# Last two weight units taken block by block, four weight slots, token-major heads, and gates kept by VectorE

## The diff under test

- Four weight slots instead of two in block 1's FFNs and output projections, in the later FFNs of block 2 and in SGU's down projection (`more_slots`); the unit takes the slot that was used longest ago. Their memory lies where the attention, or the SGU, keeps its own data at other times. Elsewhere it stays at two.
- The last two units of an FFN, an output projection and SGU's down projection run by token block: both units for block 0, then both for block 1.
- In three FFNs of block 2 the first step (the head) is token-major: block 0 is turned, split and multiplied while block 1 is still in its norm; the hidden values are then turned back by TensorE.
- In block 1 the splits of gate units come earlier. VectorE takes each gate's logits with its bias from the bank, and ScalarE takes the sigmoids in two large instructions at the branch's end. The first half of a branch's output is split ahead of its end.
- One drain of all engines after the RWKV output is gone, and some filler counts differ.

```diff
@@ unit, hi
+        oldest = sorted(k.slots, key=lambda i: k.slot_used.get(i, -1))
+        slot = oldest[1 if k.turned else 0]
...
+        k.place.append((slot, k.slot_used.get(slot)))
...
-        if n >= 2:
-            act.wait_ge(*k.s.at(*k.unit_marks[n - 2]))
-        copy_act(act, k.w.hi[:, n % 2, :], k.ring[:, n % RING, :]).then_inc(*k.s.up("w_hi", n))
+        slot, before = k.place[n]
+        if before is not None:
+            act.wait_ge(*k.s.at(*k.unit_marks[before]))
+        copy_act(act, k.slot[slot].hi, k.ring[:, n % RING, :]).then_inc(*k.s.up("w_hi", n))
@@ tails
+def pe_last_two(k, pe, of, srcs, whats, first_mark, ready):
+
+    aps = []
+    for b in range(NB):
+        for n in range(2):
+            if b == 0:
+                aps.append(unit(k, pe, *whats[n], a=2))
+                for m in ready[n]:
+                    pe.wait_ge(*k.s.at(*m))
+            a = pe_block_to_tokens(k, pe, srcs[n], aps[n], b)
+            if n:
+                a.then_inc(*k.s.up("acc", of, b))
+            elif b:
+                a.then_inc(*k.s.up(*first_mark))
+    unit_done(k, *first_mark)
+    unit_done(k, "acc", of, 1)
@@ pe_ffn
-    for j in range(FF):
+    if head:
+        pe_ffn_head(k, pe, f, gate(0), up(0), *head)
+        k.slots = FFN2_SLOTS
+    for j in range(1 if head else 0, FF):
         make(j)
-        if j:
+        if 0 < j < FF - 1:
             use(j - 1)
...
-    use(FF - 1)
+    two = (FF - 2, FF - 1)
+    pe_last_two(k, pe, f, [k.hid[:, j % 2] for j in two], [down(j) for j in two], ("down", f, FF - 2),
+                [[("hid_lo", f, j, c) for c in range(2)] for j in two])
@@ heads
+def pe_ffn_head(k, pe, f, gate, up, of, src, warm):
+
+    pe_warm(k, pe, warm, 0)
+    pe_turn_block(k, pe, of, src, 0)
+    g, u = unit(k, pe, *gate), unit(k, pe, *up)
+    first, rest = range(KT // 2), range(KT // 2, KT)
+    for b in range(NB):
+        outs = [empty(k, pe, HEAD_BANKS[b][n], (("silu", "glu")[n], f, 0, b))[:, 0:S] for n in range(2)]
+        pe_block_tok(k, pe, of, g, b, outs[0], range(KT)).then_inc(*k.s.up("gate", f, 0, b))
+        if b:
+            unit_done(k, "gate", f, 0, 1)
+            pe_turn_hidden(k, pe, f, 0)
+        pe_block_tok(k, pe, of, u, b, outs[1], first)
+        if b == 0:
+            pe_turn_block(k, pe, of, src, 1)
+        pe_block_tok(k, pe, of, u, b, outs[1], rest).then_inc(*k.s.up("upper", f, 0, b))
+    unit_done(k, "upper", f, 0, 1)
@@ gates
-def act_gate(k, act, l, br, n):
-    act.wait_ge(*k.s.at("gates", l, br, n, 1))
-    for q in range(2):
-        m = 2 * n + q
-        if br == 1:
-            act.wait_ge(*k.s.at("summed", l, 0, m))
-        act.activation(k.tmp[:, m, :], k.acc[:, 6 + q, :], ACT.Sigmoid, bias=k.col(("b_gate", l), br * 8 + m)) \
-            .then_inc(*k.s.up("sigmoid", l, br, m))
+def gate_bank(br, n):
+    return (7, 4, 7, 1)[n] if br == 2 else 7
+
+def dve_gate(k, dve, l, br, n):
+    dve.wait_ge(*k.s.at("gates", l, br, n, 1))
+    if br == 1:
+        dve.wait_ge(*k.s.at("summed", l, 0, 2 * n + 1))
+    bias = k.col(("b_gate", l), br * 8 + 2 * n, 2).unsqueeze(2).to_broadcast([P, 2, S])
+    dve.tensor_tensor(k.tmp[:, 2 * n:2 * n + 2, :], halves(k.bank[gate_bank(br, n)]), bias, ALU.add) \
+        .then_inc(*k.s.up("gate_logits", l, br, n))
+
+def act_gates(k, act, l, br):
+    for half in range(2):
+        act.wait_ge(*k.s.at("gate_logits", l, br, 2 * half + 1))
+        x = k.tmp[:, 4 * half:4 * half + 4, :]
+        act.activation(x, x, ACT.Sigmoid).then_inc(*k.s.up("sigmoid", l, br, half))
@@ act_merge
-    for q in (0, 2):
-        act_high(k, act, ("branch", l, br), k.oT, k.ox, q, *ready)
-    act_units(k, act, 2)
+    act_high(k, act, ("branch", l, br), k.oT, k.ox, 2, ("out_act", last))
+    hi(k, act)
+    act_gates(k, act, l, br)
+    hi(k, act)
@@ the end of the RWKV output, one line of each engine
-    all_drained(k, pe, "pe", "rwkv")
```

More of the change, by code:

```diff
@@ L222 @@
 TAPS = 31
+PAIR_OF_SLOTS = (0, 1)
+FFN1_SLOTS, FFN2_SLOTS, DOWN_SLOTS = (PAIR_OF_SLOTS + ((n, 0), (n, 1)) for n in ("block1", "block2", "sgu"))
 class Kernel:
@@ L237, in begin @@
         self.emptied = [()] * 8
+        self.slots, self.slot_used, self.turned = PAIR_OF_SLOTS, {}, False
         self.s.count = {}
@@ L244, in pair, with more_slots @@
         return Pair(self.sb(ctx, f"{name}_hi", shape, F32R), self.sb(ctx, f"{name}_lo", shape, F32R))
+    def more_slots(self, ctx, of, n=2, first=0):
+        w = self.pair(ctx, f"weights_{of}{first}", [P, n, UNIT])
+        for i in range(n):
+            self.slot[of, first + i] = w[:, i, :]
     def con(self, name):
@@ L661, in dve_norm, with act_residual @@
                 .then_inc(*k.s.up("made", of, b, i))
-def act_residual(k, act, of, scale):
+def act_residual(k, act, of, scale, head=False):
     act.preload_act_table(ACT.Sqrt)
     for b in range(NB):
+        if head and b:
+            act_x_block(k, act, of, 0)
         act.wait_ge(*k.s.at("neg_mean", of, b))
@@ L703, in dve_residual, with pe_features @@
     gain(0)
+    norm(0)
     add(1)
-    norm(0)
+    if head:
+        dve_x_block(k, dve, of, 0)
     gain(1)
     norm(1)
+    if head:
+        dve_x_block(k, dve, of, 1)
 def turned_bank(k, p, at=2):
     return k.bank[at + p].rearrange("p (q t) -> p q t", q=2)
-def pe_features(k, pe, of, src, taken, warm=0, at=2, made=None, midway=None):
+def pe_features(k, pe, of, src, taken, warm=0, at=2, made=None, midway=None, acc_read=()):
     pe_warm(k, pe, warm, 0)
@@ L720, in pe_features @@
         pe_warm(k, pe, warm, 0)
+    for m in acc_read:
+        pe.wait_ge(*k.s.at(*m))
     for b in range(NB):
@@ L756, in pe_to_tokens @@
     for b in range(NB):
-        for c in range(2):
-            for i in range(2):
-                a = mm3(pe, half(acc_of(k, b), i), src[:, c, b * P:(b + 1) * P], half(ap[:, c], i), start and c == 0)
+        a = pe_block_to_tokens(k, pe, src, ap, b, start)
         if marks:
@@ L784, in pe_output @@
                     a = tile(b, j)
-                if n == 3:
-                    a.then_inc(*k.s.up("acc", of, b))
-            if n < 3:
+            a.then_inc(*k.s.up("out_unit", of, n))
+        unit_done(k, "out_unit", of, n)
+    aps = []
+    for b in range(NB):
+        for n in (2, 3):
+            if b == 0:
+                aps.append(unit(k, pe, *units[n]))
+            for j in range(KT):
+                a = mm3(pe, acc_of(k, b)[:, n * S:(n + 1) * S], k.x[:, j, b * P:(b + 1) * P], aps[n - 2][:, j, :],
+                        n == 2 and j == 0)
+            if n == 3:
+                a.then_inc(*k.s.up("acc", of, b))
+            elif b:
                 a.then_inc(*k.s.up("out_unit", of, n))
-        unit_done(k, *(("acc", of, 1) if n == 3 else ("out_unit", of, n)))
+    unit_done(k, "out_unit", of, 2)
+    unit_done(k, "acc", of, 1)
 def pe_mean(k, pe, of, src, kt, mat, ready):
@@ L828, with pe_ffn @@
 FF = DFF // 256
-def pe_ffn(k, pe, f, gate, up, down, ready, beside={}):
+def pe_ffn(k, pe, f, gate, up, down, ready, beside={}, head=None, slots=None, turned_at=None):
     def make(j):
@@ L842, in make @@
         unit_done(k, "gate", f, j, 1)
+        if head and j == 1:
+            pe_turn_hidden(k, pe, f, 1)
+        k.turned = turned_at == ("up", j)
         ap = unit(k, pe, *up(j))
+        k.slots = slots or k.slots
         for c in range(2):
@@ L849, in use @@
     def use(j):
+        k.turned = turned_at == ("down", j)
         ap = unit(k, pe, *down(j), a=2)
@@ L855, in use @@
             pe.wait_ge(*k.s.at("hid_lo", f, j, c))
[L856 to L861, removed]
-    for j in range(FF):
+        pe_to_tokens(k, pe, k.hid[:, j % 2], ap, j == 0).then_inc(*k.s.up("down", f, j))
+        unit_done(k, "down", f, j)
+    if head:
+        pe_ffn_head(k, pe, f, gate(0), up(0), *head)
+        k.slots = FFN2_SLOTS
+    for j in range(1 if head else 0, FF):
         make(j)
-        if j:
+        if 0 < j < FF - 1:
             use(j - 1)
@@ L868, in pe_ffn, with x_part, part_bank, of_block @@
             beside[j]()
-    use(FF - 1)
+    two = (FF - 2, FF - 1)
+    pe_last_two(k, pe, f, [k.hid[:, j % 2] for j in two], [down(j) for j in two], ("down", f, FF - 2),
+                [[("hid_lo", f, j, c) for c in range(2)] for j in two])
+def x_part(of):
+    return lambda b, i: ("x_lo", of, b, i)
+def part_bank(k, b, i):
+    return k.bank[2 + 2 * b + i].rearrange("p (q t) -> p q t", t=P)
+def of_block(x, b, i):
+    return x[:, 4 * i:4 * i + 4, b * P:(b + 1) * P]
+def pe_turn_block(k, pe, of, src, b):
+    for i in range(2):
+        pe.wait_ge(*k.s.at("made", of, b, i))
+        empty(k, pe, 2 + 2 * b + i, ("x_lo", of, b, i))
+        for q in range(4):
+            a = pe.transpose(part_bank(k, b, i)[:, q, :], src[:, b, (4 * i + q) * P:(4 * i + q + 1) * P], k.ident)
+        a.then_inc(*k.s.up("turned_h", of, b, i))
+def pe_block_tok(k, pe, of, ap, b, out, js):
+    for j in js:
+        if j % 4 == 0:
+            pe.wait_ge(*k.s.at("x_lo", of, b, j // 4))
```

(162 more changed lines are left out.)

149 lines of the change are left out of this document (94 added, 55 removed).

## The computation

```python
f = _swiglu(_rmsnorm(h, ffn1_pre_g[l]), ffn1_w_gate[l], ffn1_w_up[l], ffn1_w_down[l])
h = h + 0.5 * _rmsnorm(f, ffn1_post_g[l])
u = _rmsnorm(h, mix_pre_g[l])
proj = u @ w_in[l]
...
g_sb, g_fx, g_mem = jnp.split(jax.nn.sigmoid(u @ w_gate[l] + b_gate[l]), N_BRANCH, axis=-1)
merged = (g_sb * (_merge_heads(o_sb) @ w_br_sb[l])
          + g_fx * (_merge_heads(o_fx) @ w_br_fox[l])
          + g_mem * (_merge_heads(o_mem) @ w_br_mem[l]))
h = h + _rmsnorm(merged @ w_out[l], mix_post_g[l])
f = _swiglu(_rmsnorm(h, ffn2_pre_g[l]), ffn2_w_gate[l], ffn2_w_up[l], ffn2_w_down[l])
h = h + 0.5 * _rmsnorm(f, ffn2_post_g[l])
```

## Where the time went without the edit

| | |
|---|---|
| time before, median of 3 | 3034.81 us (3034.55 to 3036.98) |
| the profiled execution's own time | 3042.7 us |
| its span in the trace | 3040.9 us |
| TensorE matmul busy | 2890.7 us (95%), 23792 instructions |
| VectorE busy | 1700.3 us (56%) |
| ScalarE busy | 1429.6 us (47%) |
| mean granted TensorE clock | 0.979 |
| chain that ended last | PE 82%, DVE 8%, ACT 6%, issue 2% |
| DMA | 494.27 MB, mean 163 GB/s |

### Profiler output for the unedited kernel

The page is one execution under the profiler, slowest core; times in us unless marked ns, Lnnn a source line. Parts: engine busy times, 40 slices in busy tenths (PEclk is TensorE's granted clock), DMA queues, the critical chain, the costliest instruction groups (busy, mean ns, idle before and its releaser), DMA issues.

```text
span 3040.9 us, 53997 instructions
## 1 busy us (share of the span) xinstructions
PE 2890.7 (95%) x23792; PEld 2689.9 (88%) x23792; DVE 1700.3 (56%) x1977; ACT 1429.6 (47%) x1817; POOL 163.9 (5%) x197
## 2 busy tenths in 40 slices
PE   8999998999998999999999999999998899999998
PEld 8988898999998988999998889899887899886887
DVE  5464555455555545555455655555767455575555
ACT  4455655445445556444445444444452244454444
POOL 1000010000000010001000000000001000044000
PEclk9999999999999999999999999999999999999999
DMA  6543344554543334556555445555430155551453
GB/s 246 188 174 137 135 143 153 183 191 173 188 181 139 139 139 153 178 183 223 194 182 203 152 173 191 180 191 183 160 125 17 44 180 183 186 185 54 153 184 135
DMA packets 69730, 494.27 MB, mean 163 GB/s; under 512 B 7853, under 2 KB 9421, under 8 KB 10870
## 3 DMA queue, kind: packets, MB, share of 16 engines
q1 hardware_dynamic: 64224, 465.54, 42.5%
q10 hardware_dynamic: 5274, 25.30, 2.2%
HBM read 489.70 MB, written 1.06 MB: 161 GB/s over the span
## 4 chain that ended last, share of the span: by engine, by line
PE 82%; DVE 8%; ACT 6%; issue 2%; PEld 0%; DMA 0%; ACTq 0%; POOL 0%; PEldq 0%; DVEq 0%; SPq 0%; POOLq 0%
PE front L105 53%; PE acc L105 29%; DVE weights_lo L313 3%; ACT weights_hi L118 2%; DVE tmp L690 1%; DVE h L683 1%; DVE h L698 1%; PEld acc L105 0%; DVE b_x_lo L522 0%; ACT L1111 0%; DVE b_x_lo L750 0%; PE acc L1023 0%; ACT tmp L1111 0%; DMA weight_ring<-in_weights 0%; ACT b_x_hi L118 0%
## 5 line engine op out<-in xcount | busy, mean ns | idle before, releaser
L313 DVE TENSOR_TENSOR weights_lo<-weight_ring,weights_hi 128x2048 fp32r<-128x2048 f32 x440 | 1010.0, 2296 | 914.0 <-ACT weights_hi L118 913.8
L105 PE MATMUL front<-b_x_hi,weights_hi 128*128 128x256 f32 x3568 | 1010.1, 283 | 16.4 <-DVE b_x_lo L750 10.8
L118 ACT ACTIVATE weights_hi<-weight_ring 128x2048 fp32r<-128x2048 f32 x440 | 840.0, 1909 | 392.0 <-PE acc L105 356.1
L105 PE MATMUL front<-b_x_lo,weights_hi 128*128 128x256 f32 x3568 | 1003.4, 281 | 0.0
L105 PE MATMUL front<-b_x_hi,weights_lo 128*128 128x256 f32 x3568 | 1003.1, 281 | 0.0
L105 PEld LDWEIGHTS front<-b_x_hi,weights_hi 128*128 128x128 f32 x3568 | 677.2, 190 | 33.4 <-DVE weights_lo L313 16.1
L105 PEld LDWEIGHTS front<-b_x_lo,weights_hi 128*128 128x128 f32 x3568 | 676.8, 190 | 2.7
L105 PEld LDWEIGHTS front<-b_x_hi,weights_lo 128*128 128x128 f32 x3568 | 679.2, 190 | 0.0
L105 PE MATMUL acc<-weights_lo,b_hidden_hi 128*128 128x512 f32 x832 | 327.8, 394 | 0.0
L105 PE MATMUL acc<-weights_hi,b_hidden_lo 128*128 128x512 f32 x832 | 327.5, 394 | 0.0
L105 PE MATMUL acc<-weights_hi,b_hidden_hi 128*128 128x512 f32 x832 | 327.2, 393 | 0.1
(11 more groups left out here) (493 smaller groups left out, 3901.8 us busy)
## 6 DMA issues: line engine op xcount, KB each, us to landing
weight_ring<-in_weights SPq DMA_DIRECT2D x440, 1024.0 KB, 4.8
xn<-in_norm_rows ACTq DMA_DIRECT2D x14, 1024.0 KB, 4.7
sgu_bias_row<-in_sgu_rows ACTq DMA_DIRECT2D x1, 2048.0 KB, 10.6
sgu_norm_rows<-in_sgu_rows ACTq DMA_DIRECT2D x1, 2048.0 KB, 10.5
bias_hankel<-bias_scratch ACTq DMA_DIRECT2D x1, 1536.0 KB, 6.4
h<-in_x SPq DMA_DIRECT2D x2, 512.0 KB, 5.6
mem_norm<-in_memory SPq DMA_DIRECT2D x1, 1024.0 KB, 13.3
sgu_w_spatial<-in_sgu_w_spatial ACTq DMA_DIRECT2D x1, 1024.0 KB, 4.7
```

The lines of the kernel that those rows point to most:

```text
L105: return pe.matmul(out, a, b, start=start, stop=stop, skip_group_check=True)
L118: return act.activation(out, in_, ACT.Copy, scale=scale)
L313: dve.tensor_tensor(k.w.lo[:, n % 2, :], k.ring[:, n % RING, :], k.w.hi[:, n % 2, :], ALU.subtract) \
```

## A guess before measuring

The prediction took TensorE to bound the kernel, with gains only between stages and in block 1's attention. Tails 16, heads 16, sigmoid waits 15 and net splits 3 summed to 50 us, giving 2985 us, range 2962 to 3010.

## Measured

The edit saved 1.8% of the run time.

The kernel after takes 2983.36 us (median of 4, 2975.41 to 2988.41) against 3035.82 us before (median of 4, 3034.55 to 3036.98): ratio 0.9821, 95% interval 0.9805 to 0.9837, so 50 to 59 us faster. The four executions of the kernel after had a mean granted TensorE clock between 0.987 and 0.992. The profiled one is the fastest of them (2975.41 us, clock 0.992), so the difference between the two traces, 67 us, is larger than the difference of the medians, 52 us.

A forecast was written before the change was run, and what follows sets the result against it.

The forecast's parts named there:

- 18 us for the attention: Block 1's attention: sigmoid waits go almost wholly and splits come earlier, less a cost at the branch's end; 15 + 3 us.
- 32 us for everything else: Tails and heads between stages, where needed matmuls wait for VectorE and ScalarE: 16 + 16 us.
- the waits for the sigmoids: Block 1's attention: 15.2 us in all go almost wholly, since VectorE empties the bank.
- earlier splits: Block 1's attention: splitting branch outputs and gate weights earlier may give 6 us more.
- the sigmoids at the branch's end: Block 1's attention: taking the sigmoids there costs back some 3 us.
- the nine plain tails: Block 0's residual and norm run under block 1's matmuls: 2 us in seven, 1 us per block 1 first FFN, 16 us.
- the three token-major heads: Block 2 FFN starts: TensorE restarts once block 0 is turned and split, 5.5 us in each of three places, 16 us.
- The warning that VectorE would make TensorE wait for weights: Gates and reordered splits cost 3 us at each of some 20 places; with lower clock 3045 us; chance of slower 0.04.

## Review

### Why the prediction was right in its total and wrong in its parts

The forecast was 2985 us, and 2983.36 us were measured against 3035.82 us before. That the total fits is luck: two of its terms, 18 us for the attention and 32 us for everything else, were wrong by nearly the same amount in opposite directions.

**The main cause of the measured 52 us is block 1's attention.** With the attention's changes alone, the kernel before went from 3035.8 to 2997.5 us; with everything but them it stood at 3021.7 us. So the attention gives 38 us (24 to 45 by the interval), and the tails, slots and token-major heads give 14 us (7 to 20).

**The forecast gave the attention 18 us: mis-sized, by half.** It took the waits for the sigmoids (15.2 us in all), and added 6 us for earlier splits less 3 us for the sigmoids at the branch's end.
- The earlier weight and branch splits, with the spread gate banks and the new merge order, give about 17 us, not 6: with them, but the sigmoids still on ScalarE behind every gate, the kernel took 3022.3 us against 3039.0 us of the kernel before, measured beside it. The moved sigmoids give the rest, some 20 us instead of 12.
- TensorE's clock was left out. Between 360 and 400 us of the kernel before, where 2.2 us (ahead of 367.5 us), 1.6 us (ahead of 383.6 us) and 2.4 us (ahead of 386.6 us) passed without a matmul start, the mean granted clock was 0.87: part of that time ran at 1.2 GHz instead of 2.4 GHz. In one layer's stretch the same 2096 or 2097 matmuls kept TensorE busy for 262.56 us before and 254.39 us after (clock 0.96 and 1.00): 8.2 us a layer that stand in no list of waits. (The other 16.3 us of the layer are idle time that went. The clock is not a third term beside splits and sigmoids: both shorten the idle time, and the clock follows.) To test it, 124 filler matmuls a layer were put into the waits of the kernel before: it became 4 to 11 us faster, 3030.8 us against 3039.0 us, with more work and no wait taken away from any engine; in these 40 us its clock was 0.96. With more than twice as many fillers, many of them outside the waits, the kernel became 0.9% slower (3058.7 us against 3035.8 us). The Trainium skill's page "TensorE: Matmul & The Clock Gate", section "HAM oscillation — how this bites in real kernels", describes idle gaps between bursts that take the clock back to its low level. The traces agree, with 0.87 in these 40 us before and 0.96 once fillers were there.

What was seen rightly is the mechanism of the sigmoids. Moved to VectorE's add and taken at the branch's end, they no longer hold bank 7, and their wait of 15.2 us is gone. The table loads ahead of them fell from 20 to 6. The Trainium skill's page "ScalarE: Activation LUTs", section "What ACT_TABLE_LOAD costs", gives about 1283 ns for a load, which the trace agrees with (1283 ns, twenty times). It adds a drain of about 1380 ns for every switch; here the load starts 0.03 us after the activation ahead of it (351.71 plus 0.98 us, and 352.72 us), the next activation starts within 0.02 us of the load's end (352.72 plus 1.28 us, and 354.01 us), and the measurement decides.

**The forecast gave the nine plain tails 16 us: the failed step.** It said that token block 0's residual and norm run under token block 1's matmuls, and that this wins 2 us a tail (1 us in each first FFN of block 1). In the traces the nine tails became some 5 us shorter, not 16. With the last two units run unit by unit again, and all else as in the kernel after, the time was 2981.8 us, the same within the scatter of the kernel after (2975.4 to 2988.4 us). The way out does get shorter in block 2, by 2.7 to 2.8 us from the last sum to the next weight matmul, 1.9 to 2.0 us of it by the block order. But two things were overlooked.
- The last unit's matmuls for token block 0 now come 2.8 us after the 48 matmuls begin, no longer 5.6 us, while VectorE makes one weight split more (2.3 us) ahead of the last hidden values, which so are ready after 3.6 us instead of 1.5 to 1.8. That is 0.9 us of waiting in seven places, and 48 matmuls that take 12.3 us, not 11.3. In the one FFN tail of blocks 1 and 2 without the extra split there is no wait.
- In block 1 the order changes nothing in the chain behind the second token block's sum (8.8 us to the next weight matmul in either order in the first layer's, 9.7 us in the kernel before): it is the second token block's own chain, not the first's, that sets the end.

**The forecast gave the three token-major heads 16 us together with their tails: right at the seam, partly lost behind it.** In the head that the forecast had priced, the next FFN's first matmul came 2.3 us after the last sum, not 8.4; from the last sum to the end of the first step's down unit 4.3, 5.7 and 6.0 us were won in the three heads, 16.0 us together, as forecast. But from there to the FFN's end the kernel after is slower by 2.5, 3.0 and 3.9 us, about 1 us of each the tail's wait. The rest goes with slower matmuls: from the added slots they start 0.120 us apart, from the old pair 0.113 to 0.118 us. The short tails and these losses are why tails, slots and heads gave 14 us and not 32.

**The warning that VectorE would make TensorE wait for weights did not come true.** VectorE's busy time rose by 19 us only, and TensorE's waits for the low splits of weights are 14.5 us after (9.9 and 4.6) against 24.9 us before (12.0 and 12.9). Where VectorE did hold TensorE up is the tails, with the 6.1 us of waits for hidden values.

### What to carry to other kernels

A list of waits prices only the waits. Where TensorE stands idle several times in a short stretch, compare the busy time of the same number of matmuls with a stretch at full clock, and add the difference to the price; fillers inside the waits test it cheaply, if they are counted as the matmuls they really are. Before reordering a tail so that a result is complete earlier, look at what its first matmuls consume, and at what the other engines do just ahead of that: the order that shortens the way out shortens the cover of the way in. And a total that fits doesn't prove its terms; run each half of the change alone.

### What the runs showed of the hardware

Matmuls of one shape don't all run at one pace, at full clock and with nothing waited for, and part of the difference goes with the tile that the weights lie in. In the last FFN of block 2 in the kernel before, matmuls of 256 columns start 0.113 us apart (start, us, instruction):

```profile
2503.46 0.28 PE L105 MATMUL front<-b_x_hi,weights_lo 128*128 128x256 f32 x1
2503.57 0.28 PE L105 MATMUL front<-b_x_hi,weights_hi 128*128 128x256 f32 x1
2503.69 0.28 PE L105 MATMUL front<-b_x_lo,weights_hi 128*128 128x256 f32 x1
```

In the same FFN after, from one of the added slots, 0.120 us apart:

```profile
2435.35 0.28 PE L105 MATMUL front<-b_x_hi,weights_block_lo 128*128 128x256 f32 x1
2435.47 0.28 PE L105 MATMUL front<-b_x_hi,weights_block_hi 128*128 128x256 f32 x1
2435.59 0.28 PE L105 MATMUL front<-b_x_lo,weights_block_hi 128*128 128x256 f32 x1
```

From the added slots it is 0.120 us in every FFN that uses them; from the old pair 0.118 us in block 1's FFNs, in both kernels, and 0.113 to 0.118 us in block 2. The tile alone does not set it: with the old pair alone, a step of this FFN (96 and 24 matmuls) took 16.5 us in the first steps before and 16.8 to 16.9 us in the later ones. After, with four slots, it took 16.8 to 17.1 us. Before:

```profile
2500.21 11.00 PE front L105 x96
2511.22 5.50 PE acc L105 x24
2516.71 11.00 PE front L105 x96
```

After:

```profile
2434.92 11.52 PE front L105 x96
2446.43 5.60 PE acc L105 x24
2452.03 11.22 PE front L105 x96
```

In block 1's FFNs the mean step is the same in both kernels, 17.0 us. What sets the pace was not tried and stays open.
